# Two transformer blocks on one core: more tile pairs by seven products at the start of each norm

## The chip, the cores and the metric

The kernel runs on one core of one Trainium2 chip. The metric is the device time of one execution in microseconds; all times below are microseconds unless marked ns. PE is the matrix engine TensorE (PEld its weight loads, which overlap the products), DVE is VectorE, ACT is ScalarE, Pool is GpSimd, SP is the engine that issues the transfers.

## What is computed

256 tokens of width 1024 in f32 go through a first block (two layers of ffn, mixer, cross attention, ffn) and a second block (two layers of mixer and ffn). Each stage begins with an RMS norm of x. What the change touches:

```python
# first block, mixer: 256 x 1024 tokens by w_in, split into heads and gates
proj = rms_norm(x, mix_norm[l]) @ w_in[l]
# second block, each layer
h = rmsnorm(x, attn_norm_w[l])
proj = h @ w_in[l]                      # z, xbc (conv of width 4), sc, q, k, v, gates
...
h = rmsnorm(x, ffn_norm_w[l])
u = causal_dwconv(h @ ffn_w_up[l], ffn_conv_w[l], ffn_conv_b[l])   # D_FF_2 = 2752 gate + 2752 up columns
gate, val = jnp.split(u, 2, axis=-1)
x = x + (jax.nn.silu(gate) * val) @ ffn_w_down[l]
return rmsnorm(x, final_norm_w)         # after the last layer
```

## The kernel before

The tokens lie transposed: 8 chunks of 128 features on the partitions by 256 tokens. `xT` is x, `xg` is x times the norm's gain but not yet divided by the root mean square, `hT` is `xg` times `rbc`, the reciprocal root mean square spread over all partitions. Weights come through a ring of slots, in the order of the Loader (L498), issued on SP's queue.

A product of 128 weight columns with all tokens is called a tile. Straight, a tile is 8 products of 256 tokens (`up`, L712), and it may be made of `xg` with the factor `rbc` applied to the result. Two tiles can also be made together by seven products of half the size instead of eight (`products`, L1143; Strassen's scheme in Winograd's form): 7 x 4 products of 128 tokens. For that it needs four sums of the weights' blocks, s1 to s4 (`make_sums` L2709 on DVE, or Pool's sums), and four sums of the tokens' blocks, t1 to t4 (`turn_h` L2728 on DVE, which makes `hT` first, or Pool's `pair_turned` L2466). t2 hangs on t1, and t4 on t2. The seven results are added up on ACT, DVE and Pool; in the ffn, a product that starts in a bank again waits for ACT to have copied the one before it out of it (`snapped`).

At the start of a norm everything runs in an order written out by hand on each engine, joined by semaphores. DVE writes `xg` chunk by chunk (`xg_ready`), ACT squares x into `hT`, DVE adds the squares up (to L2910, `sums_ready`). PE starts with straight tiles of `xg`; `norm_step` (L732) sets, after the first tile or in the middle of a later one, the column sums of the squares (L747) and later the spread of the factor (L761). Between them DVE scales the sum (`ms_done`), Pool raises it to the power -1/2 (`power`, L2255), and after it DVE copies `rbc` out of the bank, makes `hT` and the t's (`t_ready`). Then the pairs by seven products begin.

- **Second block's ffn** (`ffn2_s`; PE L1156, ACT L2004, DVE L2915, Pool L2432 on). 22 steps: 21 full pairs of a gate tile and an up tile, and a half-wide step, 21, of a gate and an up half in one tile. `ORDER2` is the order of the steps and `EARLY2` the number made straight: 0, 1 and 21, so five tiles. `LOADS2` is the order in which their weights come. DVE's `raw(p)` multiplies a straight result by `rbc`; ACT's `gate_tap` and `up_part` make the taps of the convolution (each waits for DVE's result); DVE's `conv` and `product` and Pool's `taps` finish it. ACT works in order: `gate_tap(p - 1)` stands between the first and the second copy (`snap`) of step p.
- **First block's mixer** (PE from L832, DVE's `proj1` L2997). Four tiles `FIRST1` straight, then 13 pairs `PAIRS1` by seven.
- **Second block's mixer**. The tokens' sums are Pool's. Ten tiles, `SLOTS2A`, are made straight (the last six in one stretch of `hT`; the last two are convolved by DVE from the bank), then 148 columns token by token (L728), one pair by seven (`pair_of(0)`, L1566) with Pool's sums of weights, and then the scores (L1592). Two more pairs come later.
- **Tail**. After the last ffn the final norm's column sums (`add_sums`, L1748) and the transposes of x back to token rows (`turn_back`, L1741) alternate on PE; DVE, Pool and the output stand behind the last sums.

The lines of the ffn on ACT that set the order:

```python
snap(0, 1, ra)
gate_tap(p - 1)
snap(1, 2, rc)
```

## Time and profile before

| | us |
|---|---|
| median of 3 runs | 2159.91 (2159.23 to 2160.05) |
| profiled execution | 2159.64 |
| its span | 2157.6 |
| PE busy | 2147.8 (100%) |
| PE weight loads busy | 2069.8 (96%) |
| DVE busy | 1533.8 (71%) |
| ACT busy | 600.7 (28%) |
| Pool busy | 495.5 (23%) |
| granted clock of PE, mean | 0.999 |
| share of the last chain on PE | 86% |

The span is the profiled execution from its first to its last instruction; what lies between it and the execution's own time is 2.0. Busy shares are means over all stages. A line of the timeline has the start of a group of alike instructions, the time to the end of the last, the engine, the line of the kernel, the operation, output and inputs with their sizes, the count, and in brackets how long the engine stood idle before it and what ended that.

### The profile page before, as it was taken

To read this page: it belongs to the slowest core of one execution; us is meant where nothing else is said; L and a number is where in the kernel's file an instruction comes from. 1 tells how busy PE (TensorE), PEld (TensorE's weight loads), DVE (VectorE), ACT (ScalarE), POOL (GpSimd) and SP (SyncE) were. 2 spreads that over 40 slices of the span, in tenths; PEclk is the share of its full clock that TensorE was granted. 3 is DMA by queue.
4 is the path that set the end of the run, shared out by engine and by line. 5 is a ranking of instruction groups with operands and counts; after the bars stand their busy time and mean duration, and the time that the engine had idled before them with its cause. 6 is when DMAs were issued, how large, how long until landed. Compare 5 with 4: busy or idle time off the path is not lost.

```text
span 2157.6 us, 44459 instructions
## 1 busy us (share of the span) xinstructions
PE 2147.8 (100%) x17652; PEld 2069.8 (96%) x17652; DVE 1533.8 (71%) x3206; ACT 600.7 (28%) x1620; POOL 495.5 (23%) x688
## 2 busy tenths in 40 slices
PE   9999999999999999999999999999999999999998
PEld 9999999899999999999998999999989999889998
DVE  6775866787776777668677777765758774758775
ACT  2210233512221122004442222202425520434530
POOL 1110005600222022100272012212214431313440
PEclk9999999999999999999999999999999999999999
DMA  9556654443664556466544456556636656637553
GB/s 257 164 161 180 165 146 132 131 157 115 180 174 158 170 164 176 157 174 162 140 127 134 157 137 176 155 179 148 176 105 174 164 161 162 176 98 183 162 165 108
DMA packets 571607, 340.43 MB, mean 158 GB/s; under 512 B 49428, under 2 KB 567432, under 8 KB 571400
## 3 DMA queue, kind: packets, MB, share of 16 engines
q1 hardware_dynamic: 566736, 335.46, 55.2%
q8 instruction: 140, 2.29, 0.5%
q10 hardware_dynamic: 4392, 1.08, 0.2%
q0 software_dynamic: 272, 1.05, 0.1%
q14 instruction: 67, 0.55, 0.1%
HBM read 336.49 MB, written 1.05 MB: 156 GB/s over the span
## 4 chain that ended last, share of the span: by engine, by line
PE 86%; issue 8%; POOLq 3%; POOL 2%; DVE 1%; DVEq 0%; ACT 0%; ACTq 0%
PE bank L1152 41%; PE bank L1230 16%; PE bank L719 8%; PE bank L788 4%; PE bank L942 4%; PE bank L1432 2%; PE bank L1399 1%; PE bank L1392 1%; PE bank L728 1%; PE bank L1102 1%; POOLq L2440 1%; POOL arena L2442 1%; PE bank L1277 1%; PE bank L902 1%; PE bank L1581 1%
## 5 line engine op out<-in xcount | busy, mean ns | idle before, releaser
L1152 PE MATMUL bank<-work,arena 128*128 128x128 f32 x3072 | 385.1, 275 | 0.0
L1152 PEld LDWEIGHTS bank<-work,arena 128*128 128x128 f32 x3072 | 363.7, 192 | 0.1
L2535 DVE TENSOR_TENSOR arena<-ring 128x512 f32<-128x512 f32 x426 | 284.1, 708 | 92.2 <-PE bank L1230 76.6
L1230 PE MATMUL bank<-gates,arena 128*128 128x128 f32 x1584 | 216.1, 275 | 0.0
L1230 PEld LDWEIGHTS bank<-gates,arena 128*128 128x128 f32 x1584 | 196.2, 192 | 0.0
L1152 PE MATMUL bank<-hT,ring 128*128 128x128 f32 x1392 | 183.9, 275 | 0.0
L2257 POOL TENSOR_TENSOR small<-small 128x2 f32<-128x2 f32 x17 | 13.4, 790 | 707.0 <-DVE small L2532 684.7
L1152 PEld LDWEIGHTS bank<-hT,ring 128*128 128x128 f32 x1392 | 169.6, 192 | 0.5 <-DVE work L2535 0.2
L1152 PE MATMUL bank<-work,ring 128*128 128x128 f32 x1264 | 166.3, 275 | 0.0
L2535 DVE TENSOR_TENSOR arena<-arena,ring 128x512 f32<-128x512 f32 (+1 forms) x213 | 148.2, 696 | 19.7
L2535 DVE TENSOR_TENSOR arena<-ring,arena 128x512 f32<-128x512 f32 (+1 forms) x213 | 146.1, 686 | 16.2 <-issue 0.4
L1152 PEld LDWEIGHTS bank<-work,ring 128*128 128x128 f32 x1264 | 153.5, 192 | 0.0
L1790 ACT ACTIVATE hT<-xT 128x512 f32<-128x512 f32 x48 | 30.0, 628 | 433.0 <-DVE xT L2538 406.8
L1230 PE MATMUL bank<-work,ring 128*128 128x128 f32 x1056 | 139.2, 275 | 0.0
L1152 PE MATMUL bank<-xg,ring 128*128 128x128 f32 x1008 | 133.5, 275 | 0.1
L1230 PEld LDWEIGHTS bank<-work,ring 128*128 128x128 f32 x1056 | 128.3, 192 | 0.5 <-DVE arena L2535 0.5
L1152 PEld LDWEIGHTS bank<-xg,ring 128*128 128x128 f32 x1008 | 122.7, 192 | 0.5 <-DVE work L2535 0.3
L2395 POOL TENSOR_TENSOR e<-e,rbc 128x256 f32<-128x256 f32 x66 | 54.2, 822 | 284.1 <-ACT e L1982 284.1
L719 PE MATMUL bank<-xg,ring 128*128 128x256 f32 x480 | 107.5, 380 | 0.0
L719 PE MATMUL bank<-hT,ring 128*128 128x256 f32 x480 | 106.9, 381 | 0.0
L1998 ACT ACTIVATE topw<-bank 128x128 f32<-128x128 f32 x172 | 47.7, 277 | 207.4 <-PE bank L1152 207.4
L719 PEld LDWEIGHTS bank<-hT,ring 128*128 128x128 f32 x480 | 90.2, 190 | 14.2 <-issue 1.7
(525 smaller groups left out, 4070.1 us busy)
## 6 DMA issues: line engine op xcount, KB each, us to landing
ring<-in_ffn_w_gu SPq DMA_DIRECT2D x174, 512.0 KB, 5.2
ring<-in_w_in SPq DMA_DIRECT2D x126, 512.0 KB, 5.2
ring<-in_ffn_w_down SPq DMA_DIRECT2D x112, 512.0 KB, 4.5
ring<-in_ffn_w_up SPq DMA_DIRECT2D x84, 512.0 KB, 5.3
ring<-in_w_out SPq DMA_DIRECT2D x16, 1024.0 KB, 4.9
ring<-in_ca_w_kv SPq DMA_DIRECT2D x8, 1024.0 KB, 4.9
ring<-in_ffn_w_down SPq DMA_DIRECT2D x24, 256.0 KB, 2.9
ring<-in_w_in SPq DMA_DIRECT2D x24, 256.0 KB, 4.0
```

The lines of the kernel that those rows point to most:

```text
L719: mm = pe.matmul(b[0:width, 0:S], view[:, c, a:a + width], src[:, c, :], start=(k == 0), stop=(k == C - 1))
L728: mm = pe.matmul(b[:, 0:width], src[:, c, t * P:(t + 1) * P], view[:, c, 0:width], start=(c == 0), stop=(c == C - 1))
L788: return pe.matmul(acc(m), view[0:r, k % 2, m * P:(m + 1) * P], self.src[0:r, self.order[k], :], start=(k == 0 and m % 2 == 0), stop=(k == ...
L902: mm = pe.matmul(out_, a[:, c, :], b_[:, c, :], start=(c == 0), stop=(c == 3))
L942: mm = pe.matmul(out_, a[:, c, :], b_[:, c, :], start=(c == 0), stop=(c == 3))
L1152: mm = pe.matmul(out_, a[:, c, :], b_[:, c, :], start=(start and c == 0), stop=(c == 3), skip_group_check=True)
L1230: mm = pe.matmul(bank[4 * half + where_][:, S * part + P * m:S * part + P * (m + 1)], stat[name][:, k, P * m:P * (m + 1)], moving, start=( ...
L1432: mm = pe.matmul(out_, a[:, c, :], b_[:, c, :], start=(snap == 0 and c == 0), stop=(c == 3), skip_group_check=True)
L1790: ins = act.activation(hT[:, 2 * k:2 * k + 2, :], xT[:, 2 * k:2 * k + 2, :], ACT.Square)
L1998: act.activation(keep[:, k, :], src, ACT.Copy).then_inc(sem["snapped"], 1)
L2395: pool.tensor_tensor(g, g, rbc[:, :], ALU.mult).then_inc(sem["gate_spread"], 1)
L2535: return v.tensor_tensor(out_, a, b, op)
```

## The change

Three stages get one more pair by seven products in place of straight tiles, each in both layers, and the tail is reordered.

1. **First block's mixer.** `FIRST1` goes from four tiles to two. Two pairs, `HEADS1`, follow by seven products of `xg`, not yet normalised; `PAIRS1` goes from 13 to 12. Pool makes their token sums as soon as `xg` is there (`head_turned`: t1, t3, then the norm's power, then t2, t4). DVE makes their weight sums (`head_sums`; those of the first pair partly ahead of the norm's factors), ACT copies the results out, Pool adds them up, and DVE multiplies by `rbc` (`head_normed`).
2. **Second block's mixer.** The last two straight tiles become `pair_of(0)`, ahead of the tokens; the pairs after it are renumbered. Pool writes the weight sums to `xg`, after a new wait for DVE (`gained_used`). DVE's two convolutions are made from SBUF, behind the compressed keys.
3. **Second block's ffn.** Straight are steps 0 and 21; step 1 is the first by seven products, q = 0, of `xg` with Pool's token sums (t1, t3, the power, t2, t4), and its result is multiplied by `rbc` on DVE (gate half) and Pool (up half). `t_ready` is waited for at q = 1. q = 0 waits for the first `gate_ready`. On DVE raw(1) moves between `hT` and its t's; the weight sums of q = 1 come ahead of conv(0). On ACT silu of the first two steps moves into q = 1.
4. **Tail.** The second `turn_back` of the first half moves behind the last column sums.

```diff
-        pair_places = [v_[:, :, :].rearrange("p (k two) s -> p k (two s)", two=2) for v_ in (memN, xg, memN)]
-        pair_kept = [scm[:, 4:6, :], zE[:, 0:2, :], zE[:, 2:4, :]]
+        pair_places = [v_[:, :, :].rearrange("p (k two) s -> p k (two s)", two=2) for v_ in (xg, memN, xg, memN)]
+        pair_kept = [zE[:, 0:2, :], scm[:, 4:6, :], zE[:, 0:2, :], zE[:, 2:4, :]]
+        pair_aside = [pair_aside[k] for k in (1, 0, 1, 2)]
+        ca = Carve(arena, 3 * 4 * 512)
+        gained_t = [ca(4, P) for _ in range(4)]
         merged_t = [t_[:, a:a + 2, :].rearrange("p a (b s) -> p (a b) s", s=P) for t_ in (b4, e4) for a in (0, 2)]
+
+        cg = Carve(g3)
+        head_t = [cg(4, P) for _ in range(4)]
+        head_places = [cg(4, 512) for _ in range(2)]
+        head_kept = [e4[:, 0:2, :], a4[:, 2:4, :]]
+        head_aside = e4[:, 2:4, :].rearrange("p a b -> p (a b)")
...
-        FIRST1 = FQ + FK[0:1]
+        FIRST1 = FQ[0:2]
+        HEADS1 = [(FQ[2], FK[0]), (FK[1], FK[2])]
...
-        PAIRS1 = (list(zip(IQ, FK[1:3] + SQ)) + list(zip(DQ, SK)) + [tuple(DK), (DSQ, DSK), (IK, GATES[0])]
+        PAIRS1 = (list(zip(IQ[0:2], SQ)) + [tuple(IQ[2:4])] + list(zip(DQ, SK)) + [tuple(DK), (DSQ, DSK), (IK, GATES[0])]
...
-        SLOTS2A = [S2[0:2], S2[2:4], [KV2, KW2], Q2, X2[0:2]]
-        SLOTS2B = [S2[4:6]]
+        SLOTS2A = [S2[0:2], S2[2:4], [KV2, KW2], Q2]
+        SLOTS2B = [X2[0:2], S2[4:6]]
...
-        ORDER2 = (0, 1, 21) + tuple(range(2, 21))
-        EARLY2 = 3
-
-        LOADS2 = (0, 1, 3, 2) + tuple(range(4, 22))
+        ORDER2 = (0, 21) + tuple(range(1, 21))
+        EARLY2 = 2
+
+        LOADS2 = (0, 2, 1) + tuple(range(3, 22))
...
+                gained_at.append(n.value("xg_ready"))
+                first_read, pairs_read = banks.released(), n.value("pair_read")
+                b11, b12, b21, b22 = xg[:, 0:4, 0:P], xg[:, 0:4, P:S], xg[:, 4:8, 0:P], xg[:, 4:8, P:S]
+                t1, t2, t3, t4 = head_t
+                heads_read = []
+                for k, tiles in enumerate(HEADS1):
+                    slots.next(len(tile_parts(tiles)))
+                    head_slots.append((slots.r, slots.loaded))
+                    a11, a12, a21, a22 = blocks_up(slots.r)
+                    s1, s2, s3, s4 = sums_of(0, P, 4, [head_places[k]])
+                    if k == 0:
+                        x_, y_ = (free("head", "act_released") for _ in range(2))
+                    else:
+                        x_, y_ = bank[6], bank[7]
+                        where["head"] += [6, 7]
+                        banks.queue += [(6, "act_released"), (7, "act_released")]
+                    heads_read.append(banks.released("act_released"))
+                    done = n("head_turned", 2) if k == 0 else n.value("head_turned")
+                    pe.wait_ge(sem["head_sums"], n("head_sums"))
+                    for out_, a, b_, ahead in ((y_[:, 0:P], a11, b11, None), (x_[:, S + P:2 * S], s1, t1, done - 1),
+                                               (y_[:, P:S], s3, t3, None), (x_[:, 0:P], a12, b21, None),
+                                               (x_[:, P:S], s2, t2, done), (x_[:, S:S + P], a22, t4, None),
+                                               (y_[:, S:S + P], s4, b22, None)):
+                        if ahead:
+                            pe.wait_ge(sem["head_turned"], ahead)
+                        if a is s2:
+                            pe.wait_ge(sem["head_sums"], n("head_sums"))
+                        for c in range(4):
+                            mm = pe.matmul(out_, a[:, c, :], b_[:, c, :], start=(c == 0), stop=(c == 3))
+                    mm.then_inc(sem["head_done"], 1)
...
+                        if f < 21:
+                            b = free("up_done")
+                        else:
+                            b = bank[7]
+                            where["up_done"].append(7)
+                            banks.queue.append((7, "dve_released"))
...
-                pe.wait_ge(sem["t_ready"], n("t_ready"))
...
+                    ra, rb, rc = (bank[k][:, 0:P] for k in SETS[q % 2])
+                    src = hT if q else xg
...
+                    def ahead(k):
+
+                        if k in (1, 2):
+                            pe.wait_ge(sem["sums_made"], 2 * i + k)
+                        if q == 0 and k == 1:
+                            pe.wait_ge(sem["gained_turned"], n("gained_turned"))
+
+                    pe.wait_ge(sem[slots.loaded[0]], slots.loaded[1])
+                    if q == 0:
+                        pe.wait_ge(sem["gate_ready"], gate0 + 1)
                     if q == 1:
+                        pe.wait_ge(sem["t_ready"], n("t_ready"))
                         pe.wait_ge(sem["dve_released"], banks.released())
+                        banks.set_free([(b, None) for b in (2, 3, 0, 1)])
                     if q >= 2:
                         pe.wait_ge(sem["gate_ready"], gate0 + EARLY2 + q - 1)
                         pe.wait_ge(sem["snapped"], snap0 + 5 * (q - 1))
                     products(((a11, b11, ra, 0, True), (s1, t1, rc, 0, True), (s2, t2, ra, 1, False),
                               (s4, b22, rc, 2, False), (s3, t3, ra, 3, False), (a12, b21, rb, 0, True),
-                              (a22, t4, ra, 4, False)), snap0 + 5 * q)
+                              (a22, t4, ra, 4, False)), snap0 + 5 * q, ahead)
...
                 tiles_of(SLOTS2A)
+                pair_of(0)
                 tokens(len(TOK2), 148, hT)
-                pair_of(0)
-                pe.wait_ge(sem["dve_released"], banks.released() - 2)
+                pair_of(1)
+                pe.wait_ge(sem["dve_released"], banks.released())
...
-            for t in range(T):
-                turn_back(0, t)
+            turn_back(0, 0)
             squares = 4 * 6 * DEPTH
             pe.wait_ge(sem["sq_done"], squares + 3)
             add_sums(b, (6, 7))
             pe.wait_ge(sem["sq_done"], squares + 4)
             add_sums(b, (2, 3), stop=True).then_inc(sem["mean_summed"], 1)
+            turn_back(0, 1)
...
+            def head_turned(l):
+
+                b11, b12, b21, b22 = xg[:, 0:4, 0:P], xg[:, 0:4, P:S], xg[:, 4:8, 0:P], xg[:, 4:8, P:S]
+                t1, t2, t3, t4 = head_t
+                pool.wait_ge(sem["xg_ready"], gained_at[l])
+                pool.tensor_tensor(t1, b12, b11, ALU.subtract)
+                pool.tensor_tensor(t3, b22, b12, ALU.subtract)
+                pool.drain().then_inc(sem["head_turned"], 1)
+                power(rstd[:, :], ms[:, :], 2)
+                pool.tensor_tensor(t2, b22, t1, ALU.subtract)
+                pool.drain()
+                pool.tensor_tensor(t4, b21, t2, ALU.subtract).then_inc(sem["head_turned"], 1)
...
+                b11, b12, b21, b22 = xg[:, 0:4, 0:P], xg[:, 0:4, P:S], xg[:, 4:8, 0:P], xg[:, 4:8, P:S]
+                t1, t2, t3, t4 = gained_t
+                pool.wait_ge(sem["xg_ready"], gained_at2[l])
+                pool.tensor_tensor(t1, b12, b11, ALU.subtract)
+                pool.tensor_tensor(t3, b22, b12, ALU.subtract)
+                pool.drain()
+                power(rstd[:, :], ms[:, :], 2)
+                pool.tensor_tensor(t2, b22, t1, ALU.subtract)
+                pool.drain()
+                pool.tensor_tensor(t4, b21, t2, ALU.subtract).then_inc(sem["gained_turned"], 1)
 
...
+                    ins = pool.tensor_tensor(b4[:, p % 4, P:S], keep[:, 3, :], keep[:, 1, :], ALU.add)
+                    if q == 0:
+                        pool.drain()
+                        pool.wait_ge(sem["snapped"], snap0 + 5)
+                        ins = pool.tensor_tensor(b4[:, p % 4, :], b4[:, p % 4, :], rbc[:, :], ALU.mult)
+                    ins.then_inc(sem["up_summed"], 1)
...
+                if k == 0:
+                    pool.wait_ge(sem["gained_used"], n("gained_used"))
...
                 pair_sums(l, 0)
+                pair_sums(l, 1)
                 pair_adds(0)
-                pair_sums(l, 1)
+                pair_adds(1)
                 pair_sums(l, 2)
-                pair_adds(1)
+                pair_sums(l, 3)
                 pair_adds(2)
-                power(rstd[:, :], ms[:, :], 2)
+                pair_adds(3)
...
                 row_factors(make_sums)
                 raw(0)
-                turn_h()
-                raw(1)
+                turn_h(between=lambda: raw(1))
+                make_sums()
                 conv(0)
-                raw(2)
-                conv(1)
-                make_sums()
-                product(0)
-                conv(2)
                 for p in range(EARLY2, len(ORDER2)):
                     j, q = p % 4, p - EARLY2
-                    _, rb, rc = (bank[k][:, 0:P] for k in SETS[1 - q % 2])
+                    _, rb, rc = (bank[k][:, 0:P] for k in SETS[q % 2])
                     keep = snaps[p % 2]
                     p0, k0 = n.value("product_done"), n.value("snapped")
                     v.wait_ge(sem["snapped"], k0 + 3)
                     v.wait_ge(sem["product_done"], p0 + 4)
                     tt(a4[:, j, P:S], keep[:, 2, :], rc, ALU.add)
                     v.wait_ge(sem["product_done"], p0 + 6)
-                    tt(a4[:, j, 0:P], keep[:, 0, :], rb, ALU.add).then_inc(sem["gate_ready"], 1)
-                    if p < len(ORDER2) - 1:
+                    ins = tt(a4[:, j, 0:P], keep[:, 0, :], rb, ALU.add)
+                    if q == 0:
+                        v.drain()
+                        ins = tt(a4[:, j, :], a4[:, j, :], rbc[:, :], ALU.mult)
+                    ins.then_inc(sem["gate_ready"], 1)
+                    if q == 0:
+                        make_sums()
+                        conv(1)
+                    elif p < len(ORDER2) - 1:
+                        if q == 1:
+                            product(0)
...
+                def head_sums(k):
+                    r, loaded = head_slots[len(HEADS1) * l + k]
+                    a11, a12, a21, a22 = blocks_up(r)
+                    s1, s2, s3, s4 = sums_of(0, P, 4, [head_places[k]])
+                    v.wait_ge(sem[loaded[0]], loaded[1])
+                    tt(s1, a21, a22, ALU.add)
+                    tt(s3, a11, a21, ALU.subtract).then_inc(sem["head_sums"], 1)
+                    yield
+                    v.drain()
+                    tt(s2, s1, a11, ALU.subtract)
+                    v.drain()
+                    tt(s4, a12, s2, ALU.subtract).then_inc(sem["head_sums"], 1)
+                    yield
+
+                def head_normed(k):
+                    v.wait_ge(sem["head_added"], len(HEADS1) * l + k + 1)
+                    for j, (name, i, _) in enumerate(HEADS1[k]):
+                        stt(DEST1[name][:, i, :], head_kept[k][:, j, :], SCALE1.get(name, 1.0), rbc[:, :],
+                            ALU.mult, ALU.mult)
+
+                first = head_sums(0)
+                next(first)
+                row_factors(lambda: next(first))
+                for k in range(2):
+                    tt(hT[:, 4 * k:4 * k + 4, :], xg[:, 4 * k:4 * k + 4, :], spread(4), ALU.mult)
+                for _ in head_sums(1):
+                    pass
+                t1, t2, t3, t4 = (Th[:, k, :, :] for k in range(4))
+                b11, b12, b21, b22 = hT[:, 0:4, 0:P], hT[:, 0:4, P:S], hT[:, 4:8, 0:P], hT[:, 4:8, P:S]
+                tt(t1, b12, b11, ALU.subtract)
+                tt(t3, b22, b12, ALU.subtract)
+                v.drain()
+                tt(t2, b22, t1, ALU.subtract)
+                v.drain()
+                tt(t4, b21, t2, ALU.subtract).then_inc(sem["t_ready"], 1)
+                make_sums()
...
+                    if q in (1, 2):
+                        head_normed(q - 1)
...
+                v.drain().then_inc(sem["gained_used"], 1)
...
+                v.wait_ge(sem["pair_added"], 4 * l + 1)
+                for i in range(2):
+                    conv(i, pair_kept[0][:, i, :])
```

Not shown are the new semaphores and waits on ACT and DVE that follow from these, and the swapped pairs of banks (`SETS`).

## Rows read from the trace of the kernel before

**Rows 1.** Busy table of the page: us, share of the span, instructions.

```profile
PE 2147.8 (100%) x17652; PEld 2069.8 (96%) x17652; DVE 1533.8 (71%) x3206; ACT 600.7 (28%) x1620; POOL 495.5 (23%) x688
```

**Rows 2.** Chain of waits: start us, us, engine, output, line, instructions.

```profile
105.53 6.25 PE bank L1152 x56
...
227.01 6.91 PE bank L719 x32
```

**Rows 3.** Timeline, Pool and DVE side by side: start, us, line, operation.

```profile
1488.96 1.08 DVE L2535 TENSOR_TENSOR arena<-bank,rbc 128x256 f32<-128x256 f32 x3
...
1489.12 1.27 POOL L2471 TENSOR_TENSOR work<-hT 128x512 f32<-128x512 f32 x1 [4.90 <-DVE hT L2535]
...
1507.90 1.28 POOL L2494 TENSOR_TENSOR memN<-ring,memN 128x512 f32<-128x512 f32 x1
...
1508.13 1.32 DVE L2535 TENSOR_TENSOR arena<-a 128x256 f32<-128x256 f32 x1
...
1618.80 1.43 POOL L2442 TENSOR_TENSOR arena<-arena 128x254 f32<-128x254 f32 x1
...
1961.26 0.64 POOL L2442 TENSOR_TENSOR arena<-arena 128x254 f32<-128x254 f32 x1
```

**Rows 4.** Timeline, start of the second block's ffn, first layer.

```profile
1605.47 3.43 PEld L719 LDWEIGHTS bank<-xg,ring 128*128 128x128 f32 x16
...
1607.56 1.95 DVE L2535 TENSOR_TENSOR hT<-hT 128x512 f32<-128x512 f32 x3
...
1609.56 0.52 PEld L747 LDWEIGHTS bank<-consts,hT 128*128 128x128 f32 x4 [0.67 <-DVE hT L2535]
...
1612.47 1.29 DVE L2535 TENSOR_TENSOR arena<-ring 128x512 f32<-128x512 f32 x2 [2.10 <-DMA ring<-in_ffn_w_up]
...
1613.68 10.23 PEld L719 LDWEIGHTS bank<-xg,ring 128*128 128x128 f32 x48
...
1615.23 0.42 DVE L2630 COPY rbc<-bank 128x256 f32<-128x256 f32 x1
...
1616.85 2.89 DVE L2535 TENSOR_TENSOR hT<-xg,rbc 128x1024 f32<-128x1024 f32 x2
...
1630.29 0.97 PEld L1152 LDWEIGHTS bank<-hT,ring 128*128 128x128 f32 x8
...
1636.70 0.97 PEld L1152 LDWEIGHTS bank<-hT,ring 128*128 128x128 f32 x8
```

**Rows 5.** Timeline, the same ffn, Pool and ACT.

```profile
1610.45 0.69 POOL L2257 TENSOR_TENSOR small<-small 128x2 f32<-128x2 f32 x1 [24.79 <-DVE small L2532]
...
1632.09 0.59 ACT L2008 ACTIVATE e<-a,vecs 128x256 f32<-128x256 f32 x1
...
1632.58 0.27 ACT L2049 ACTIVATE dmask<-bank 128x128 f32<-128x128 f32 x1
```

**Rows 6.** Timeline, start of the first block's mixer, first layer.

```profile
221.28 1.95 DVE L2535 TENSOR_TENSOR hT<-hT 128x512 f32<-128x512 f32 x3
...
224.24 0.63 PEld L747 LDWEIGHTS bank<-consts,hT 128*128 128x128 f32 x4
...
225.31 1.11 POOL L2257 TENSOR_TENSOR small<-small 128x2 f32<-128x2 f32 x1 [68.24 <-DVE small L2532]
...
233.74 0.97 PEld L1152 LDWEIGHTS bank<-hT,ring 128*128 128x128 f32 x8 [0.23 <-DVE work L2535]
```

**Rows 7.** Timeline, the second block's mixer, both layers.

```profile
1490.62 20.70 PEld L719 LDWEIGHTS bank<-hT,ring 128*128 128x128 f32 x96
...
1522.67 3.81 DVE L2538 SCALAR_TENSOR_TENSOR work<-bank,consts 128x256 f32<-128x256 f32 x8 [4.32 <-PE bank L1592]
...
1910.91 1.46 PEld L959 LDWEIGHTS bank<-consts,work 128*128 128x128 f32 x12 [1.03 <-ACT work L1976]
```

**Rows 8.** Timeline, the end of the kernel, weight loads.

```profile
2147.71 0.94 PEld L1745 LDWEIGHTS bank<-consts,xg 128*128 128x128 f32 x8
```

**Rows 9.** Timeline, the start of the kernel, products.

```profile
1.22 4.38 PE L1704 MATMUL bank<-b 128*128 128x256 f32 x10 [1.22 <-DVEq L3599]
```

More of the change, by code:

```diff
@@ L609, in _ @@
                     ld.cols(io["w_in"], l, tile_parts(tiles), ("proj_done", len(tiles)))
+                for tiles in HEADS1:
+                    ld.cols(io["w_in"], l, tile_parts(tiles), ("head_done", 1))
                 for tiles in PAIRS1:
@@ L2140, in _ @@
                     seen("act", "proj_done")
+                for k in range(len(HEADS1)):
+                    head_copied(len(HEADS1) * l, k)
                 pairs1()
@@ L2412, in _ @@
                     gates_spread()
+                head_turned(l)
+                for k in range(len(HEADS1)):
+                    head_adds(k)
                 n("snapped", 4 * (len(PAIRS1) + 8))
-                power(rstd[:, :], ms[:, :], 2)
                 gate_turned()
@@ L3019, in proj1 @@
                 for q, tiles in enumerate(PAIRS1):
-                    ra, rb, rc = (bank[k][:, 0:P] for k in SETS[1 - q % 2])
+                    ra, rb, rc = (bank[k][:, 0:P] for k in SETS[q % 2])
                     keep = snaps[q % 2]
```

111 lines of the change are left out of this document (66 added, 45 removed).

## The prediction

> **What bounds the kernel now.** I read the busy table first [rows 1]: PE 2147.8 us of a span of 2157.6, DVE, the next, 1533.8. So a change pays only if it takes work off PE, and costs wherever it makes PE wait. The chain of waits that ended last, read next, is PE work nearly end to end, and two of its rows give the currency of this change: a pair of 128-column tiles by seven products takes 6.25, two straight tiles 6.91 [rows 2]. Each pair moved from straight to seven saves 0.66; there are six of them (two of each kind of stage), 3.96 in all. Then I read the timeline around the four places where the change acts, for what ends last there: at the start of each norm it is DVE, which makes the squares' adds, the normalised tokens and the weight sums [rows 4, 6]. Last I looked for stretches where Pool and DVE work at once, since the change gives Pool token sums in just those stretches [rows 3].
>
> **What Pool and DVE do to each other.** A 128x512 sum takes 1.27 on Pool and 0.65 on DVE with Pool quiet [rows 3, 4]. A DVE sum of only 128x256, begun at 1508.13 just behind a Pool sum of 1507.90, took 1.32 and ended 0.27 after it, twice the time for half the elements [rows 3]. The other way, a Pool sum of 0.64 took 1.43 during DVE's hT products [rows 3]. DVE products with an operand in PSUM ran at 0.36 each while Pool summed [rows 3]. I read this as instructions with SBUF operands alone on DVE, and Pool's, going by turns, one whole instruction at a time; 1.41 passes from one Pool sum to the next so. The Trainium skill, "SBUF — State Buffer", section "Who interferes with whom", has a rule for it: an exclusive lock on a port pair, held for the whole instruction by whichever began first. The trace agrees with its 1.32 against 0.65. The rule speaks against this change; by it the sum is the forecast, without it the rival "no turns" below.
>
> **Second block's ffn, twice** (times of the first layer). Before: tile 0's first half straight from 1605.47, the squares' adds on DVE from 1607.56 for 1.95, PE's column sums at 1609.56 after a gap of 0.67, the next half, the spread of rstd, three halves from 1613.68 for 10.23 (a half is 3.43), then products; at 1630.29 tiles 0, 1, 21 and 2 are done [rows 4]. After: 0 and 21 straight, 1 and 2 by products: the same point is the start of q2.
> (a) PE's work: -0.66.
> (b) Pool begins t1, t3 when the last xg is written, at about 1607.64, inside the adds. First add to 1608.25, two turns of Pool at 1.41 with the second add between, the third add 0.28 behind: 1608.25 + 2.82 + 0.28 = 1611.35 against 1609.51. PE waits for all of the 1.8, since the column sums stand in its order ahead of the next half: the gap grows from 0.67 to some 2.5.
> (c) PE: sums 1611.4, half to 1615.15, spread, tile 21 from 1615.5 to 1618.96. The power (0.69 [rows 5]) stands behind t1, t3 on Pool and is there by 1614; t2 and t4 behind it, done by 1616.5, both before PE asks. Tile 1's weights are now the second load, so DVE's wait of 2.10 for the transfer [rows 4] goes and its sums start at 1612.2, but by turns with Pool's three instructions: the copy of rbc, 1615.23 before, comes at 1616.8.
> (d) q0 starts at 1618.96. Its fourth product overwrites a bank that ACT copies out in its second copy; that stands on ACT behind the tap of tile 21, which needs raw(1), moved behind the hT products on DVE. From 1616.8: rbc and raw(0) to 1618.0 as before (1.2), hT 2.89, raw(1) 0.5: 1621.4; tap 0.59, copy 0.27 [rows 5], hand-overs: 1622.6. Three products of 0.9 end at 1621.65: wait 0.95.
> (e) q1 starts at 1618.96 + 6.25 + 0.95 = 1626.2. Its fourth product waits in the same way behind the tap of tile 1, which DVE makes only after t1 to t4 of hT (2.8, four of 0.65 and hand-overs), q1's weight sums (2.8, from 1612.47 to the rbc copy), conv(0) (1.0) and two half-width sums and a product by rbc (1.05): 1621.4 + 7.65 = 1629.1; tap, copy, hand-overs: 1630.4. Three products end at 1628.9: wait 1.5.
> (f) q2 starts at 1626.2 + 6.25 + 1.5 = 1633.95 against 1630.29: +3.66. Before, the pair from there took 6.41, 0.16 over 6.25 [rows 4]; that goes: **+3.5**, twice **+7.0**. After that DVE's work for a tile fits in 6.25 again, and nothing gives it back. Bounds: if nothing waits, -0.66 - 0.16 = -0.85; if the turns also lengthen hT and the sums of (e) by one Pool turn, +4.5.
>
> **First block's mixer, twice.** Four straight tiles and 13 pairs become two and 14: -0.66, and some 0.1 of PE's wait of 0.23 for DVE ahead of the first pair [rows 6]. Pool begins t1, t3 in the adds of 1.95 from 221.28; but PE asks for their sum only at 224.24, 1.0 after they end, in mid-tile [rows 6]: of 1.82 some 0.87 shows. The power, 1.11 here beside DVE's sums [rows 6], meets more of DVE's: +0.34. The first pair's sums are 0.15 late. 1.36 - 0.76 = **+0.6**, twice **+1.2**. Bounds -0.75 to +1.5 (nothing hidden).
>
> **Second block's mixer, twice.** Two straight tiles become a pair ahead of the tokens: -0.66. On Pool the new sums stand behind the four token sums begun at 1489.12 [rows 3] and a new wait for DVE's first four tiles (the place they are written to, xg, is free only then); 1489.12 + 8 x 1.27 is 1499.3, with waits 1500.3, and PE comes at 1490.62 + 4 x 3.45 = 1504.4 [rows 7]. The later pairs' sums, queued behind on Pool, were waiting for transfers. The two tiles' convolutions on DVE (some 4) move from the bank to behind the compressed keys, into an idle of 4.32 ahead of 1522.67 [rows 7]. **-0.65**, twice **-1.3**. Bounds -0.66 to +0.35, if PE's wait for ACT further on (1.03 ahead of 1910.91 [rows 7]) takes the gain and the convolutions come late.
>
> **Tail.** The last sums of squares go ahead of one of two batches of four transposes (half of 0.94 [rows 8]); the way from there is DVE, Pool, output. **-0.45**, bounds -0.47 to 0, if ACT's last square is late.
>
> **Sum.** Against the profiled execution, 2159.64 (span 2157.6 and 2.0 around it; 0.27 under the median of 2159.91): 7.0 + 1.2 - 1.3 - 0.45 = 6.45, so 2166.1, told as **2166.0**.
>
> **Rivals.** *No turns* where it counts: the adds stay at 1.95. Then q0 starts at 1617.1 and the waits of (d) and (e) are 0.2 and 1.8, so the ffn is +1.2; the mixer -0.75: 2.4 - 1.5 - 1.3 - 0.45 = -0.85, **2158.8**. For it: no row shows these squares' adds beside Pool. Against: the same instructions elsewhere [rows 3].
> *All covered*, the other side: PE never waits for what was added. What decides is whether DVE has hT and q1's sums done 1.5 to 2 earlier than in (d) and (e), so that ACT is past its taps at the third product. Then the ffn gives -0.85, the mixer -0.75: -1.7 - 1.5 - 1.3 - 0.45, **2154.7**. For it: DVE is busy 71% [rows 1]; against: it is the last at every norm [rows 4, 6].
> *The clock falls.* In (b) PE stands for 2.5 in one piece. After the idle start of the program ten records took 438 ns each [rows 9], half the pace of 216 (6.91 for 32 [rows 2]), so 1.2 GHz against 2.4; four microseconds at that pace lose 2, twice 4: **2170**. Against it: the largest gap of the stages read, the same 1.03, is followed by twelve loads in 1.46, 0.121 each as in the eight from 1630.29 [rows 4]. The Trainium skill, "TensorE: Matmul & The Clock Gate", section "Part 1: The HAM clock gate (the "warmup" mystery)", has PE's clock halved when it idles; the ten records agree, and no row of before has an idle of this size.
>
> **How the numbers follow.** Forecast 0.56 (own range 2163 to 2169), no turns 0.18, all covered 0.18, clock 0.08. About 0.2%, 4.3 us, is what a measurement of this kernel can tell from no change: from 2155.6 to 2164.2. Of the forecast 0.06 lies in it. Slower 0.50 + 0.08 = 0.58, same 0.18 + 0.06 = 0.24, faster 0.18. The range, 2155 to 2170, leaves out half of "all covered" and half of the clock's, 0.13, and takes in the ffn's bounds from -0.85 to +4.5.
>
> **What would show it.** In each ffn: the squares' adds 3.8 long with Pool's two sums between them; 2.5 of idle PE ahead of the column sums; PE waiting for ACT inside q0 and q1, 0.95 and 1.5; q2 starting 28.5 after the first half (24.8 before to the same point). In the first block's mixer 0.9 more ahead of the column sums. In the second block's mixer the scores 0.65 earlier. The forecast is wrong if the adds still take 2, or if ACT's copies are there when PE asks.

## The result, and the profile after

The changed kernel takes 2171.84 us (median of 6 executions, 2171.18 to 2173.47) against 2159.93 before: 11.9 more, a ratio of 1.0057 with a 95% interval of 1.0047 to 1.0067. It is slower, as forecast, but by nearly twice the forecast's 6.1. The profiled execution took 2173.47 (span 2171.4), with one other the longest of the six; the other four lie between 2171.18 and 2171.88. The mean granted clock on record is 0.998 in the two long ones and 0.999 to 1.000 in the four.

The busy table of the changed kernel answers to [rows 1]: PE is busy for 2.1 more, although six pairs were meant to save 3.96, and Pool for 60 more. Of these 6.1 together, 3.4 come from two stretches at a lower clock, shown below; the rest is not explained here.

```profile
PE 2149.9 (99%) x17796; PEld 2074.1 (96%) x17796; DVE 1566.5 (72%) x3220; ACT 606.8 (28%) x1634; POOL 555.6 (26%) x746
```

The waits of PE's weight loads, over the whole changed kernel: line waited, engine and line waited for, us in total, times, the longest.

```profile
PEld bank L762 <- DVE hT L2659: 6.6, 5, 2.1
...
PEld bank L1198 <- issue: 4.3, 3, 2.0
PEld bank L1198 <- ACT topw L2125: 3.4, 2, 1.7
```

L762 are the column sums of the squares, L1198 the seven products. Before, the largest wait in the stages read was 1.03 [rows 7]. To see where they stand, I set the starts of the same PE work in the two traces side by side (lines of the kernel before):

```
                                        before     after   later by
first block's mixer, layer 1 over      321.49    323.84     2.35
ahead of its second layer              957.00    960.61     (0.66 of 3.61 is the new gap)
first block's mixer, layer 2 over     1053.94   1059.06     5.12
second block's mixer begins           1480.76   1486.17     5.41
its scores (L1592)                    1521.92   1526.68     4.75
ffn, layer 1 over (L1230)             1743.12   1752.56     9.44
scores, layer 2                       1857.51   1866.30     8.79
ahead of ffn, layer 2 (L1671)         1912.53   1920.96     8.43
ffn, layer 2 over                     2078.66   2092.91    14.25
end (L1752)                           2148.72   2162.53    13.81
```

Of 13.8 in this execution the two ffns hold 4.7 and 5.8, the first block's mixer 2.1 and 2.2, and the second block's mixer and the tail give back 0.66, 0.65 and 0.44. The rest is in pieces of up to 0.4. The two ffns' figures contain what the clock cost there, which the run without the new pairs of the mixer separates below.

**The ffn.** The timeline of its start in the first layer, in the columns of [rows 4]:

```profile
1610.23 3.43 PEld L734 LDWEIGHTS bank<-xg,ring 128*128 128x128 f32 x16
...
1611.96 3.75 DVE L2659 TENSOR_TENSOR hT<-hT 128x512 f32<-128x512 f32 x3
1612.12 1.64 POOL L2544 TENSOR_TENSOR arena<-xg 128x512 f32<-128x512 f32 x1 [21.70 <-DVE xg L2655]
1613.73 1.71 POOL L2545 TENSOR_TENSOR arena<-xg 128x512 f32<-128x512 f32 x1
1615.77 0.52 PEld L762 LDWEIGHTS bank<-consts,hT 128*128 128x128 f32 x4 [2.11 <-DVE hT L2659]
...
1616.21 5.01 PEld L734 LDWEIGHTS bank<-xg,ring 128*128 128x128 f32 x16
...
1635.92 0.97 PEld L1198 LDWEIGHTS bank<-hT,arena 128*128 128x128 f32 x8 [1.69 <-ACT topw L2125]
...
1639.49 0.97 PEld L1198 LDWEIGHTS bank<-hT,ring 128*128 128x128 f32 x8
```

The adds of the squares take 3.75 where they took 1.95 [rows 4], with Pool's t1 and t3 between; PE stands 2.11 for them. The half-tile behind it takes 5.01 where one takes 3.33 to 3.43. Later PE stands 1.69 in q1 for a copy on ACT. q2 begins 29.26 after the first half; the same point came after 24.8 before.

The clock explains the 5.01. Stretches of the changed kernel: bounds, length, busy time and instructions of PE, PEld, DVE, ACT and Pool, granted clock of PE, DMA share, GB/s.

```profile
1616.20:1621.20 5.00, 5.00 (x17) 4.09 (x17) 4.60 (x5) 0.00 (x0) 4.09 (x4) 0.66 0.40 97
...
1955.80:1959.20 3.40, 3.40 (x18) 3.01 (x19) 3.00 (x4) 0.00 (x0) 2.78 (x3) 1.00 0.54 136
...
1974.00:1979.30 5.30, 4.25 (x23) 4.25 (x24) 4.99 (x9) 2.90 (x9) 1.99 (x3) 0.68 1.09 269
```

The first and the second are the same half-tile, each right behind a gap of 2.1, in the two layers: at a mean clock of 0.66, so for a part of it at 1.2 GHz, and at the full 2.4 GHz. In the second layer the clock fell later, behind the waits in q0 and q1 (the third stretch). The first fall made PE's work 1.7 longer (5.01 - 3.33), the second as much by its mean clock (0.32 of 5.30). The kernel loses less than that, since a later wait of PE shrinks by what PE comes late; the runs below show how much.

**The first block's mixer**, first layer, in the columns of [rows 6]:

```profile
225.40 0.52 PEld L762 LDWEIGHTS bank<-consts,hT 128*128 128x128 f32 x4 [0.89 <-DVE hT L2659]
...
236.15 1.17 POOL L2463 TENSOR_TENSOR e<-e 128x256 f32<-128x256 f32 x1
...
236.81 1.92 DVE L2659 TENSOR_TENSOR work<-hT,work 128x512 f32<-128x512 f32 x2
...
238.65 2.08 DVE L2659 TENSOR_TENSOR work<-ring 128x512 f32<-128x512 f32 x2
...
242.35 0.97 PEld L1198 LDWEIGHTS bank<-hT,ring 128*128 128x128 f32 x8 [1.97 <-issue]
```

The gap of 0.89 ahead of the column sums is the forecast one. The 1.97 ahead of the first normalised pair is not: it stood at 0.23 [rows 6]. In the second layer it is 1.98. DVE comes to that pair's weight sums (238.65) last of all, behind a second new set of weight sums and the t's, and by turns with Pool, which adds up the results of the first new pair (L2462 to L2468) at just that time.

**The second block's mixer**: the row of the scores' factors that answers to [rows 7]. DVE arrives at it without idle time, straight from the moved convolutions, where it had 4.32 of idle before; PE's scores came 0.66 earlier all the same.

```profile
1527.42 3.81 DVE L2662 SCALAR_TENSOR_TENSOR work<-bank,consts 128x256 f32<-128x256 f32 x8
```

### The profile page after: what moved, and what is told of

It is laid out like the page before. It is cut to its first block, busy times and chain, and to the rows that moved or that the text cites. A ratio compares the mean times of both kernels' runs of the same rounds, so it can differ in the third digit from the quotient of the medians.

```text
span 2171.4 us, 44927 instructions
## 1 busy us (share of the span) xinstructions
PE 2149.9 (99%) x17796; PEld 2074.1 (96%) x17796; DVE 1566.5 (72%) x3220; ACT 606.8 (28%) x1634; POOL 555.6 (26%) x746
## 4 chain that ended last, share of the span: by engine, by line
PE 69%; issue 20%; POOLq 4%; POOL 4%; DVE 2%; DVEq 1%; ACT 0%; ACTq 0%
PE bank L1198 32%; PE bank L1295 13%; PE bank L734 5%; PE bank L988 3%; PE bank L803 3%; PE bank L1497 2%; PE bank L1646 1%; PE bank L1464 1%; PE bank L1457 1%; PE bank L1148 1%; POOLq L2556 1%; PE bank L743 1%; POOL arena L2558 1%; PE bank L1342 1%; PE bank L948 1%
## 5 line engine op out<-in xcount | busy, mean ns | idle before, releaser
L1198 PE MATMUL bank<-work,arena 128*128 128x128 f32 x3072 | 386.4, 275 | 0.5 <-DVE arena L2659 0.3
L1198 PEld LDWEIGHTS bank<-work,arena 128*128 128x128 f32 x3072 | 364.7, 192 | 0.9 <-DVE arena L2659 0.5
L2659 DVE TENSOR_TENSOR arena<-ring 128x512 f32<-128x512 f32 (+1 forms) x430 | 288.5, 712 | 87.7 <-PE bank L1295 73.1
L1198 PE MATMUL bank<-hT,ring 128*128 128x128 f32 x1360 | 180.0, 275 | 3.6 <-issue 3.6
L1198 PEld LDWEIGHTS bank<-hT,ring 128*128 128x128 f32 x1360 | 165.9, 192 | 4.0 <-issue 4.0
L1198 PE MATMUL bank<-work,ring 128*128 128x128 f32 x1248 | 164.2, 275 | 0.0
L2659 DVE TENSOR_TENSOR arena<-ring,arena 128x512 f32<-128x512 f32 (+1 forms) x215 | 151.9, 707 | 16.0
L1198 PEld LDWEIGHTS bank<-work,ring 128*128 128x128 f32 x1248 | 151.6, 192 | 0.0
L1198 PE MATMUL bank<-xg,ring 128*128 128x128 f32 x1040 | 137.7, 275 | 0.1
L1198 PEld LDWEIGHTS bank<-xg,ring 128*128 128x128 f32 x1040 | 126.7, 192 | 0.6 <-DVE work L2659 0.3
L2075 ACT ACTIVATE dmask<-bank 128x128 f32<-128x128 f32 x168 | 46.6, 277 | 197.3 <-PE bank L1198 188.1
L734 PE MATMUL bank<-hT,ring 128*128 128x256 f32 x416 | 93.0, 381 | 0.2 <-DVE work L2662 0.2
L734 PEld LDWEIGHTS bank<-hT,ring 128*128 128x128 f32 x416 | 78.1, 190 | 12.7 <-issue 1.9
```

What stands on the lines that cost most here:

```text
L734: mm = pe.matmul(b[0:width, 0:S], view[:, c, a:a + width], src[:, c, :], start=(k == 0), stop=(k == C - 1))
L1198: mm = pe.matmul(out_, a[:, c, :], b_[:, c, :], start=(start and c == 0), stop=(c == 3), skip_group_check=True)
L2075: act.activation(keep[:, k, :], src, ACT.Copy).then_inc(sem["snapped"], 1)
L2659: return v.tensor_tensor(out_, a, b, op)
```

## The experiments

### Two parts alone

Kernel: the hunks of the second block's mixer and of the tail, nothing else of the diff.

> Only the pair of the second block's mixer and the tail's reordering are made; the ffns and the first block's mixer are as before. Theory (each part acts alone, and these two take work off PE that nothing hides): -0.66 and -0.65 in the two mixers, up to -0.36 at the later wait of PE for ACT, -0.44 in the tail, as the changed kernel's trace shows them: about 2157.8, ratio 0.9990. Rival (PE comes earlier to a wait that stood after the mixer anyway, and the gain is lost there): 2159.5 or more, ratio 1.000.

Measured 2158.13 (11 executions, 2157.56 to 2159.09), ratio 0.9993, interval 0.9984 to 1.0002; the kernel before, measured beside it, 2159.92. In the trace -0.66 and -0.65 stand at the two mixers and -0.44 in the tail. The -0.36 stands, but not at the wait for ACT (1.02 here, 1.03 before): PE's gap ahead of the column sums of the first layer's ffn is 0.31 where it was 0.67 [rows 4]. So these parts act as forecast, by the trace; the whole-kernel interval touches no change.

### Pool's sums beside the adds, and nothing else

```diff
 (before, Pool, ffn2_s)
+pool.wait_ge(sem["xg_ready"], gained_at2[l])
+pool.tensor_tensor(gained_t[0], xg[:, 0:4, P:S], xg[:, 0:4, 0:P], ALU.subtract)
+pool.tensor_tensor(gained_t[2], xg[:, 4:8, P:S], xg[:, 0:4, P:S], ALU.subtract)
+pool.drain()
 power(rstd[:, :], ms[:, :], 2)
```

> The kernel before, and in each of the second block's two ffns Pool makes t1 and t3 of the unnormalised tokens as soon as they are written, ahead of its power; nobody reads them. Theory (DVE's adds of the squares and Pool's sums go by turns): the three adds take 3.75 instead of 1.95, PE's gap ahead of the column sums is 2.1 in both layers (0.67 and 0.31 before), +3.2 in all, about 2163.1; if PE's clock falls behind each gap 1.7 more a time, up to 2166.5. Rival (the changed kernel's longer gap has another cause, its new waits or its order of banks): adds of 1.95, 2159.9.

Measured 2164.56, ratio 1.0024 (1.0014 to 1.0034). Its timeline, first layer:

```profile
1608.66 3.76 DVE L2542 TENSOR_TENSOR hT<-hT 128x512 f32<-128x512 f32 x3
...
1612.47 0.52 PEld L749 LDWEIGHTS bank<-consts,hT 128*128 128x128 f32 x4 [2.47 <-DVE hT L2542]
```

The work of the ffn is as before, and two unread sums of Pool make the adds 3.76 long and PE's gap longer by 1.80 (2.47 for 0.67) and, in the second layer, by 1.81 (2.12 for 0.31). The rival falls. The eight executions lie in three places: four at 2163.57 to 2163.86, one at 2165.25, three at 2166.56 to 2166.72, steps of some 1.5 as for no, one and two falls of the clock. The profiled one (2163.82) shows none. Of the others only the mean granted clock is on record: 0.999 in the four, 0.998 in the one and 0.997 in the three. That fits no, one and two falls, but no fall was seen in a trace of this kernel.

With t1 alone (the line of `gained_t[2]` left out):

> The kernel before, and in each of the second block's two ffns Pool makes t1 alone of the unnormalised tokens, ahead of its power; nobody reads it. With two such sums the adds took 3.76 and PE's gap was 2.1 to 2.5, and the executions lay at 2163.6, 2165.3 and 2166.7. Theory (each Pool sum costs DVE one turn of 0.9, and the second group of times is PE's clock after the longer gap): the adds take 2.85, +0.9 a layer, 2161.7, all executions within 0.7 of each other. If the clock also falls behind the shorter gap: some executions at 2163.2 and above. If one sum hides in DVE's hand-overs: 2160.

Measured 2161.50 (ten executions, 2161.11 to 2162.48), ratio 1.0008 (0.9998 to 1.0018).

```profile
1608.28 2.86 DVE L2541 TENSOR_TENSOR hT<-hT 128x512 f32<-128x512 f32 x3
...
1611.19 0.52 PEld L749 LDWEIGHTS bank<-consts,hT 128*128 128x128 f32 x4 [1.57 <-DVE hT L2541]
```

1.95, 2.86, 3.76: one Pool sum costs DVE 0.91 and two 1.81. The executions lie in one group 1.4 wide, wider than the expected 0.7, with none near a second group.

### The mixer as before

Kernel: the diff without the first block's mixer.

> The changed kernel with the first block's mixer as before. Theory (the two pairs on unnormalised tokens cost 2.1 and 2.2 at that place in the trace, and 0.4 just behind it in the first layer): about 2171.84 - 4.7 = 2167.1. Rival (the delay there is not the mixer's, and the stages behind would have lost it as well): 2170 or more.

Measured 2167.91 (2166.32 to 2168.19), ratio 1.0036 (1.0023 to 1.0050): by the medians the new pairs cost 3.9, as the theory had it within 0.8. Its profiled execution shows a granted clock of 1.00 behind both gaps of 2.12 and in all stages, so here the ffn stands without a fall, first layer:

```profile
1606.56 3.43 PEld L731 LDWEIGHTS bank<-xg,ring 128*128 128x128 f32 x16
1612.10 0.52 PEld L759 LDWEIGHTS bank<-consts,hT 128*128 128x128 f32 x4 [2.12 <-DVE hT L2587]
...
1623.17 0.97 PEld L1164 LDWEIGHTS bank<-xg,arena 128*128 128x128 f32 x8 [0.74 <-ACT dmask L2080]
...
1631.40 0.97 PEld L1164 LDWEIGHTS bank<-hT,arena 128*128 128x128 f32 x8 [1.69 <-ACT topw L2080]
...
1634.97 0.97 PEld L1164 LDWEIGHTS bank<-hT,ring 128*128 128x128 f32 x8
```

q2 begins 28.41 after the first half, with 0.74 in q0 and 1.69 in q1. In the second layer it begins 28.75 after it, where the old kernel came to the same point after 24.46. There q1 has one more wait:

```profile
1967.87 0.97 PEld L1164 LDWEIGHTS bank<-work,arena 128*128 128x128 f32 x8 [0.49 <-DVE arena L2587]
```

From the scores to the end of the ffn, and from the start ahead of the second ffn to its end, the two ffns cost this much more than before:

```
                              layer 1   layer 2
changed, a fall in each          4.69      5.82
this run, no fall                3.84      4.59
```

So the two falls added 0.85 and 1.23 to the changed kernel in its profiled execution, 2.1 together, and not twice 1.7: in the first layer PE came so late behind the fall that the wait of 0.74 in q0 is gone. Two executions of this run with a mean clock of 1.000 lie 1.6 apart (2166.32 and 2167.94), so a distance of that size alone does not name the clock.

### ACT's copies ahead of its taps

```diff
 snap(0, 1, ra)
-gate_tap(p - 1)
+if q > 1: gate_tap(p - 1)
 snap(1, 2, rc)
 ...
 snap(3, 5, ra)
+if q < 2: gate_tap(p - 1)
+if q == 1:
+    act.wait_ge(sem["up_summed"], n("up_summed"))
+    for tap in (2, 1, 0):
+        up_part(p - 1, tap)
```

> The changed kernel, but on ACT in the first two steps by seven products of each second-block ffn all four copies out of the banks stand ahead of the taps of the step before. Theory (PE's waits inside these steps, 1.69 in q1 of both layers and 0.75 in q0 of the second, are the order on ACT, copy behind tap behind DVE): they go, -4.1, less some 0.5 a layer for q1's weight sums, which DVE ends at the same time as before: 2171.84 - 3.5 = about 2168; 1.7 less if the second layer's fall of the clock goes with them. Rival (DVE is late in any case, and PE waits as long for its results one product or one step later): 2171 to 2172.

Measured 2170.87 (2170.59 to 2171.52), ratio 1.0052: 1.0 less, not 3.5. The wait of 1.69 has gone and another stands a step later, in q2:

```profile
1640.60 0.97 PEld L1198 LDWEIGHTS bank<-work,arena 128*128 128x128 f32 x8 [1.95 <-issue]
```

There PE waits for ACT's first copy of q2, behind silu of the first three steps, and those for DVE's conv(1) and conv(2). The order on ACT only set where PE waited; that DVE is late set how long. My theory for this run fell, the rival held (0.1 below its 2171 to 2172).

### The power ahead of Pool's sums

```diff
+power(rstd[:, :], ms[:, :], 2)
 pool.tensor_tensor(t1, b12, b11, ALU.subtract)
 pool.tensor_tensor(t3, b22, b12, ALU.subtract)
 ...
-power(rstd[:, :], ms[:, :], 2)
```

> The changed kernel, but Pool makes the power ahead of all four token sums, in the second block's ffns and in the first block's mixer, so that its sums no longer meet the adds of the squares; they meet DVE's weight sums instead. Theory A (what is lost in the ffn is PE's gap ahead of the column sums, and the clock behind it): -1.4 and -1.8 and the falls, about 2167. Theory B, formed after the copies were moved (DVE's whole chain from the adds to the taps of tile 1 is what PE waits for, in one place or another; the turns move along it): the gaps of 2.1 go, q1 waits longer by nearly as much, and only falls of the clock that the gap set off are saved: 2169.5 to 2171.5.

Measured 2172.03 (2171.86 to 2173.13), ratio 1.0057. The ffn of the first layer:

```profile
1612.65 3.43 PEld L734 LDWEIGHTS bank<-xg,ring 128*128 128x128 f32 x16
1616.39 0.52 PEld L762 LDWEIGHTS bank<-consts,hT 128*128 128x128 f32 x4 [0.31 <-DVE hT L2659]
...
1628.33 0.97 PEld L1198 LDWEIGHTS bank<-xg,arena 128*128 128x128 f32 x8 [1.61 <-ACT dmask L2125]
...
1636.55 0.97 PEld L1198 LDWEIGHTS bank<-hT,arena 128*128 128x128 f32 x8 [1.69 <-ACT topw L2125]
...
1640.12 0.97 PEld L1198 LDWEIGHTS bank<-hT,ring 128*128 128x128 f32 x8
```

The gap is 0.31, as small as ever before the change, and q2 begins 27.47 after the first half, 0.94 less than 28.41: of the 1.8 that the gap lost, 0.9 came back as a longer wait in q0. In the first block's mixer the new pairs now waited 2.43 for t1 and t3, in both layers:

```profile
230.18 3.17 PEld L883 LDWEIGHTS bank<-gates 128*128 128x128 f32 x16 [2.43 <-POOLq L2443]
```

Behind both of these waits the clock fell (0.82 from 228 to 232 and 0.75 from 232 to 236 in the first layer, 0.59 from 968 to 972 in the second), and a third time in the second layer's ffn. So the whole is no faster: the mixers, with these falls in them, lost 1.3 a layer against the changed kernel, and the ffns gained 0.94 a layer. For the ffn theory A is right in half of the 1.8 and theory B in the other half; the measured 2172.03 is neither's.

### Pool's adds of the first new pair later

```diff
+pool.wait_ge(sem["sums_made"], first_made[l])
 for k in range(len(HEADS1)):
     head_adds(k)
```

> The changed kernel, but in the first block's mixer Pool's adds for the two new pairs wait until DVE has made the weight sums of the first normalised pair. Theory (PE's new wait of 1.97 ahead of that pair is DVE's chain, lengthened by turns with those adds: the t's took 3.5 for 2.75, the weight sums 3.6 for 2.8): the wait falls to about 0.5, -1.5 a layer, about 2168.9. Rival (the chain is late for its own length, the adds don't matter): 2171.5 or more.

Measured 2178.45, ratio 1.0086 (1.0073 to 1.0100): 6.6 more. First layer:

```profile
240.37 0.97 PEld L1199 LDWEIGHTS bank<-hT,ring 128*128 128x128 f32 x8 [0.46 <-issue]
...
245.40 0.97 PEld L1199 LDWEIGHTS bank<-work 128*128 128x128 f32 x8 [3.16 <-ACT dmask L1990]
```

The wait of 1.97 became 0.46, as expected of the turns. But ACT stood in `head_copied(1)` for Pool's adds, with the copies of the next pair queued behind it, and PE waited 3.16 for those. Behind this wait the clock fell in both layers (0.85 from 244 to 248 and 0.72 from 248 to 252 in the first), so some 1.7 of the 3.3 that a layer of this mixer loses against the changed kernel is the clock. I had not followed that queue.

### Without the token sums

In the ffn (q0's t's are blocks of `xg`, Pool makes the power alone):

> The changed kernel without Pool's four token sums in the second block's ffns: q0 takes blocks of the tokens in their place (this part of the computation is left out, four sums of 128x512 per ffn), all else in the changed order. It separates the turns from DVE's own longer order. If the turns are the loss: the adds take 1.95 again, q0's weight sums 2.85, and from the first half to q2 pass 24.5 to 25.5 in place of 29.3 and 30.4: about 2171.84 - 9.5 = 2162. If the order of DVE and ACT is (tile 1 and 2 by products follow the norm with less straight work to hide DVE behind): only the gap, the falls of the clock and part of the waits go, 2166 to 2168.

Measured 2166.03 (2165.16 to 2167.30), 5.8 less than the changed kernel; no fall of the clock in the profile. q2 begins 25.77 after the first half, and the wait in q1 is still there:

```profile
1609.69 3.43 PEld L734 LDWEIGHTS bank<-xg,ring 128*128 128x128 f32 x16
...
1631.89 0.97 PEld L1198 LDWEIGHTS bank<-hT,arena 128*128 128x128 f32 x8 [1.69 <-ACT topw L2125]
...
1635.46 0.97 PEld L1198 LDWEIGHTS bank<-hT,ring 128*128 128x128 f32 x8
```

So both theories hold a part: the turns with these sums cost 28.41 - 25.77 = 2.6 of the layer, and what the longer gap can set off in the clock; DVE's own order keeps 0.95 more than before (25.77 against 24.82).

In the first block's mixer:

> The changed kernel without Pool's four token sums in the first block's mixer: the two new pairs take blocks of the tokens in their place (this part is left out), all else in the changed order. If the turns with these sums are the loss: the gap of 0.9 ahead of the column sums goes, DVE's chain to the first normalised pair is some 2.5 shorter and the wait of 1.97 shrinks to below 0.5: -2.4 a layer, about 2167. If DVE's own added weight sums (two sets of 2.85) and the turns with Pool's adds of the results are the loss: -0.9 for the gap, a wait as long or longer ahead of the pair: 2170 to 2171.

Measured 2166.54 (2166.14 to 2167.62), 5.3 less. First layer:

```profile
240.02 0.97 PEld L1198 LDWEIGHTS bank<-hT,ring 128*128 128x128 f32 x8 [0.23 <-issue]
```

With the same two sets of weight sums on DVE and the same adds of the results on Pool the wait is back at 0.23, and DVE begins that pair's weight sums at 235.88 instead of 238.65. Place by place the mixers, 2.1 and 2.2 dearer than before in the changed kernel, are 0.45 and 0.35 cheaper here. So the turns with the four token sums are enough to make the whole loss. The turns with the adds lie on the same chain: moving them away took most of the wait of 1.97 too, in the run with Pool's adds later. The ffns of this run, as changed and again without a fall, cost 3.8 and 4.6, as in the run without the new pairs.

### A shorter chain on DVE

DVE makes q0's weight sums between the chunks of x, where it had idle gaps of about 2, q0's results ahead of conv(0), and Pool the power first.

```diff
 (DVE, boundary)
+if steps: next(steps, None)        # s1, s3, then s2, s4 of q0
 ...
-row_factors(make_sums)
+row_factors()
 ...
 make_sums()
-conv(0)
 (q == 0, behind its results)
+conv(0)
```

> The changed kernel, with DVE's chain in the second block's ffn shortened: the weight sums of q0 (2.85) are made in DVE's idle gaps of about 2 between the chunks of x, before the norm; the power stands ahead of Pool's token sums; and q0's results are put together ahead of conv(0). Theory B (DVE's chain sets the time): tiles 0, 21, 1, 2 take some 24.5 from the first half to q2, as before the change or 0.3 less, in place of 29.3 and 30.2: -5.0 and -6.1, 2171.84 - 11 = about 2161. Theory A (gap and clock alone): -3.3 and the falls, about 2167. Rival (Pool's own sums are late for q0's second product): PE waits there, 2163 to 2166.

Measured 2166.60 (2166.51 to 2167.38), ratio 1.0033: 5.2 less, half of what theory B had. The same without the first block's pairs:

> The same shortened ffn, with the second block's mixer and the tail as changed and the first block's mixer as before. By theory B: 2158.13 of the version with these two alone, less 0.5 a layer: about 2157.1. If the ffn only breaks even: 2158.1. If the earlier sums cost the chunks of x time: 2159 or more.

Measured 2162.61 (2161.96 to 2162.96), 4.5 more than the two good parts alone. Its waits: 0.56 in q0 behind hT on DVE (3.62, by turns with Pool's taps and last token sum), 0.72 in q1, 1.26 in q2. Last, the token sums on DVE, so that Pool has the power alone:

> The shortened ffn of the run before without Pool's token sums in it: DVE makes them itself (four of 0.65), in its idle 3.62 between the scaled sum of the squares and the copy of rbc, so nothing of Pool stands beside hT, which took 3.62 there; the first block's mixer as before, the second's and the tail as changed. If the turns on hT make the last waits (0.56, 0.72 and 1.26 a layer): 2.0 to 2.5 a layer less than 2162.61, about 2158, no more than a few tenths from the version with the old ffn (2158.13). If the waits are the taps' and silu's order on ACT: 2161 or more.

Measured 2160.82 (2160.12 to 2161.47), ratio 1.0003 (0.9994 to 1.0012). First layer:

```profile
1627.30 0.97 PEld L1164 LDWEIGHTS bank<-hT,arena 128*128 128x128 f32 x8 [0.72 <-ACT topw L2080]
...
1633.99 0.97 PEld L1164 LDWEIGHTS bank<-work,arena 128*128 128x128 f32 x8 [1.25 <-issue]
```

The wait in q0 is gone (0.19 in the second layer), those in q1 and q2 are not. DVE makes the t's, sums and convolutions in a row there; that this row sets them is argued from its order, and no run takes it apart. No form of this ffn tried here is as fast as the old one; the best version is that of the two parts alone, 2158.13.

## Why the prediction was right and wrong

**The turns: right, and the price too.** The adds came to 3.75 (3.8 told), with Pool's two sums between them. Each Pool sum costs DVE 0.91, measured alone, and Pool itself loses: 1.64 and 1.71 for 1.27. The Trainium skill, "SBUF — State Buffer", section "Who interferes with whom", has a DVE instruction with two SBUF inputs contend with a GpSimd instruction that reads SBUF, over a shared port pair under an exclusive lock; the runs with one and two unread sums agree, 0.91 and 1.81.

**The ffn: right in its steps, short in its sum.** Without a fall of the clock q2 begins 28.41 after the first half in the first layer; the forecast said 28.5, with 0.95 in q0 and 1.5 in q1 where 0.74 and 1.69 stand. The gap is 2.1 and not the 2.5 told, because the changed second block's mixer by itself shortens it from 0.67 to 0.31. To the end of the stage, though, the two ffns cost 3.8 and 4.6 without a fall, 8.4 against the 7.0 told. The term that was too small is step (f), which doubled the first layer and expected a gain of 0.16 in q2. PE stands 0.33 there instead, in the second layer q1 waits 0.49 more, and the old kernel was 0.36 quicker to the same point (24.46 against 24.82). What I had not seen is that steps (b), (d) and (e) are one thing: moving any one of them moved the wait.

**The clock: the rival of 0.08 came true in part.** In the profiled execution the clock fell once behind the gap of (b) and once, in the other layer, behind the waits of (d) and (e). A fall was priced at 2; it made PE's work 1.7 longer and the kernel 0.85 and 1.23 longer, 2.1 together where twice 2 was told. The price was read from the ten slow records at the start, and the profile shows a granted clock of 1.00 over them (1.20 to 5.60), so the granted clock does not show what made those slow. How many falls the median execution had is not on record: one of the four shorter executions, 2171.18, has a mean clock of 1.000, where a fall would take 0.0008 off it (1.7 of 2169), so it had none; the others have 0.999, which leaves it open. The Trainium skill, "TensorE: Matmul & The Clock Gate", section "Part 1: The HAM clock gate (the "warmup" mystery)", has an idle PE fall to half its clock; the trace agrees in kind, not each time.

**The first block's mixer: mis-sized, and the step is known.** +0.6 was told, 2.1 and 2.2 came. The gap at the column sums was right (0.87, measured 0.89); the power, told to be 0.34 slower than its 1.11, took 0.69. The step that failed is the one that let PE arrive at the first normalised pair with "some 0.1" of the old wait of 0.23 gone: it summed up the turns at the adds and the power, and not along DVE's chain to the last weight sums, which now end it. That wait grew to 1.97, and it goes when the token sums are left out. The upper bound, 1.5 with nothing hidden, left the term out.

**The second block's mixer and the tail: right** to a hundredth or two (-0.65 told, -0.66 and -0.65; -0.45 told, -0.44). The later wait for ACT, which was to eat a gain by its bound, gave 0.36 instead in the changed kernel.

Together: the mixers with 4.2 for 1.2 and the ffns with 8.4 for 7.0 turn the forecast's 6.45 into 10.9, which is 2170.5 and already past the range's end of 2170. Falls of the clock come on top in the executions that have them, 2.1 in the profiled one; the rest up to the median, 1.3, is not assigned. The range missed because it took in the ffns' bounds and not the mixer's, and because the mixer's 2.1 lies past its own bound of 1.5. One bound is added wrongly: -0.66 - 0.16 is -0.82 and not -0.85; nothing hangs on it.

## What to carry to other kernels

An engine that is free is not free help: where it shares SBUF with the engine that PE waits for, an instruction of 1.27 on Pool cost 0.91 on DVE, more than the 0.65 that DVE needs to do the same sum. When a stage begins with a chain on one engine, sum that chain to its very last consumer, with all turns in it, before saying what an earlier start of PE is worth: here, moving ACT's copies, Pool's power or Pool's adds mostly moved the wait to another place. A saving of 0.66 on a pair does not pay where the two straight halves that it replaces (6.9) were the work behind which DVE caught up.

## What was not expected of the hardware

The same half-tile behind the same gap of 2.1 ran at a mean granted clock of 0.66 in one layer and of 1.00 in the other. Five kernels here have that gap (2.11 or 2.12) in both layers: the changed one, the one with ACT's copies first, the one with Pool's adds later, the one without the new pairs and the one without the mixer's token sums. In their profiled executions the clock fell right behind 3 of the 10 gaps, always in the first layer. Behind the mixer's waits of 2.43 and of 3.16 it fell in both layers each time. With the gap at 1.57 (one sum of Pool) the profile shows no fall, and all ten executions lay within 1.4 of each other.
